# Loading and transposing the second column half of x later at the start of a three-layer block kernel

## The chip, the cores and the metric

The kernel runs on one core of one Trainium2 chip. What is measured is the device time of one execution in microseconds (us); the value given for a kernel is the median of its runs. TensorE (PE) does the matmuls, VectorE (DVE) and ScalarE (ACT) work on tiles, GpSimd (POOL) does small things, and SyncE (SP) issues nearly all DMAs.

## What is computed

The reference runs three transformer layers over x of 256 rows and 1024 columns in f32. Only its first lines matter here: the first layer normalises x and multiplies it by one wide weight matrix, whose columns are the queries, keys and values of a sparse attention, the inputs of an index that picks keys (ki, wi, qi), and the input of a pooling.

```python
def rms_norm(x, g):
    y = x32 * lax.rsqrt(jnp.mean(x32 * x32, axis=-1, keepdims=True) + EPS)
    return (y * g.astype(jnp.float32)).astype(x.dtype)
...
h = rms_norm(x, norm_mix_g[layer])
...
proj = h @ w_in
q, k, v, qi, ki, wi, u = jnp.split(proj, offsets, axis=-1)
...
score = jnp.einsum('bths,bth->bts', rel, wb.astype(jnp.float32)) * IDX_SCALE
_, sel = lax.top_k(score, n_sel)
```

## The kernel before

Every f32 matmul is made of three faster ones: an operand is split into a rounded part (high) and the rest (low), and high times high, high times low and low times high are added up. Weights come in units of at most 128 x 2048 elements, numbered from 0 in the order of their use. SP loads a unit into `raw`, ACT makes `high` of it, DVE (for two units POOL) makes `low`, and PE multiplies. `raw`, `high` and `low` are rings of three slots. SP loads a unit into a slot when `low` of the unit three before is done (`ring_slot_free`). Every engine works through its own list in the order in which the code is written, and semaphores order the engines against each other.

The first layer's weights are units 0 to 7, each covering half of the 1024 rows of the matrix. Units 0 and 2 are the 68 columns of ki and wi (68 KB per DMA, two DMAs each). Units 1 and 3 are 512 columns of k, v and qi (two DMAs of 512 KB each), and they are split in two halves (`split_high_halves`, lines 796 and 798, and `split_low_halves`, lines 1290 and 1293). Units 4 to 7 follow in the same size, split whole (lines 783 and 1277). Units 0 and 1 need columns 0 to 511 of x, units 2 and 3 columns 512 to 1023.

x is used transposed, in eight tiles of 128 columns by 256 rows, numbered kk. SP loads x in four DMAs of 256 KB, row half t and column half q, in the order of `FIRST_ORDER`: (0, 0), (1, 0), (0, 1), (1, 1). PE transposes each quarter with four matmuls against the identity (`first_x_T`, line 2219), 16 in all, tiles 0 to 3 from column half 0 and tiles 4 to 7 from column half 1. A tile is ready when its row half t = 1 is transposed. ACT then writes the rounded part, scaled by the norm's gain (`first_x_high`, line 1061), and DVE the rest (`first_x_low`, line 1618).

PE then runs `index_unit(0)` (unit 0, 12 small matmuls, lines 2238 to 2240, each group of three waiting for its x tile), unit 1 (`wide(U_KVQI, 0)`), `index_unit(1)` (unit 2) and unit 3 (`wide(U_KVQI, 1, mid=index_kw)`). Within `wide_unit` the order for the first half of a matrix is: eight products of `high` for row half 0, then `mid` if one is given, eight for row half 1, then eight with `low`. `index_kw` (line 2247) transposes the result of units 0 and 2 in the middle of unit 3. It needs that result copied from psum by ACT (`kw_copied`, line 1082). On ACT's list that copy stands behind the rest of x, units 2 and 3, the row sums of squares (line 822) and the split of unit 4.

Of the kernel before, what the change touches and what calls it, by code (L numbers as in the profile page):

```python
# [145 lines left out]
def program(nc, x, norm_mix_g, norm_ffn_g, ev_w_in, ev_w_out, ev_q_norm_g, ev_k_norm_g, ev_pool_w,  # L146
# [30 lines left out]
    FIRST_KVQI, U_KVQI = 1, 2  # L177
# [29 lines left out]
    with ExitStack() as ctx:  # L207
# [205 lines left out]
        def bank(b, c0=0, c1=512):  # L413
            return psum[:, b, c0:c1]
# [21 lines left out]
        FIRST_ORDER = ((0, 0), (1, 0), (0, 1), (1, 1))  # L436

        def first_xT_out(kk):

            return bank(FIRST_XT_BANKS[kk], 0, SEQ)  # L440
# [17 lines left out]
        def reads_before(unit):  # L458

            s = chunk_set(unit)  # L460
            earlier = [reads for u, ss, reads in wide_chunks if ss == s and u < unit]
            return earlier[-1] if earlier else []

        def chunk_set(unit):
            return next(s for u, s, _ in wide_chunks if u == unit)
# [53 lines left out]
        def landed_count(n):  # L519

            m = RING_AT[n]
            return 32 * (m // RING + 1) - 16 * sum(1 for u in HALVED if u <= n and u % RING == m % RING)
# [32 lines left out]
        def _(sp):  # L555
            def ring_slot_free(n):
                m = RING_AT[n]
                if m >= RING:
                    sp.wait_ge(low_ready, RING_UNITS[m - RING] + 1)
                return m % RING  # L560

            def load(n):
                r = ring_slot_free(n)
                for k0, cols, src in units[n]:
                    rows = src.shape[0] // P
                    dst = raw[:, r, k0 * cols:(k0 + rows) * cols].rearrange("p (k c) -> p k c", k=rows)
                    done = first_half_in[HALVED.index(n)] if n in HALVED and k0 == 0 else landed[r]
                    sp.dma_start(dst, src.rearrange("(k p) c -> p k c", p=P)).then_inc(done, 16)
# [78 lines left out]

            ARENA_FREE = (U_EOUT + 5, U_FFN[1] + 1, U_WO + 3)

            for t, q in FIRST_ORDER:  # L650
                sp.dma_start(xs[:, t, q * 512:(q + 1) * 512], x[0, t * P:(t + 1) * P, q * 512:(q + 1) * 512]
                             ).then_inc(x_in[t][q], 16)
            def load_consts(first, last, done):

                c0, c1 = CONST_COLS[first][0], sum(CONST_COLS[last])
                sp.dma_start(cst[:, c0:c1], consts[:, c0:c1]).then_inc(done, 16)

            early = U_EOUT
            for n in range(early):
                load(n)  # L660
                if n == U_POOL:
                    load_consts("causal", "keep", masks_in)
                if n == U_Q:
                    load_consts("bands", "bands", bands_in)
                if n == U_Q + 1:
                    load_consts("rope", "rope", rope_in)
            n = early
# [105 lines left out]
        def _(act):  # L773
            def split_high(n):

                if n >= N_UNITS:
                    return
                r = RING_AT[n] % RING
                cols = sum(s.shape[0] // P * c for _, c, s in units[n]) if units[n] else UNIT
                act.wait_ge(landed[r], landed_count(n))  # L780
                if n >= RING:
                    act.wait_ge(unit_used, n - RING + 1)
                nc.scalar.activation(high[:, n % RING, 0:cols], raw[:, r, 0:cols], ACT.Copy).then_inc(high_ready, 1)  # L783
# [274 lines left out]
            def first_x_high(kk):  # L1058

                act.wait_ge(first_xT, kk + 1)  # L1060
                nc.scalar.activation(xh[:, kk, :], first_xT_out(kk), ACT.Copy, scale=first_gain[:, kk:kk + 1]
                                     ).then_inc(first_high, 1)

            first_x_high(0)
            first_x_high(1)
            split_high(0)
            first_x_high(2)
            first_x_high(3)
            split_high_halves(FIRST_KVQI)
# [200 lines left out]
        def _(dve):  # L1270
            def split_low(n):

                if n >= N_UNITS:
                    return
                cols = sum(s.shape[0] // P * c for _, c, s in units[n]) if units[n] else UNIT
                dve.wait_ge(high_ready, n + 1)
                nc.vector.tensor_tensor(low[:, n % RING, 0:cols], raw[:, RING_AT[n] % RING, 0:cols],  # L1277
                                        high[:, n % RING, 0:cols].bitcast(F32), ALU.subtract).then_inc(low_ready, 1)
# [336 lines left out]
            def first_x_low(kk):  # L1615

                dve.wait_ge(first_high, kk + 1)
                nc.vector.scalar_tensor_tensor(out=xl[:, kk, :], in0=first_xT_out(kk), scalar=first_gain[:, kk:kk + 1],
                                               in1=xh[:, kk, :].bitcast(F32), op0=ALU.mult, op1=ALU.subtract
                                               ).then_inc(first_low, 1)  # L1620

            dve.wait_ge(first_gain_T, 1)
            nc.vector.tensor_copy(first_gain[:], bank(FIRST_GAIN_BANK, 0, KD)).then_inc(first_gain_ready, 1)
            dve.wait_ge(first_gain_ready, 1)
            first_x_low(0)
            first_x_low(1)
            split_low(0)
            first_x_low(2)
            first_x_low(3)
            split_low_halves(FIRST_KVQI)  # L1630
# [261 lines left out]
        def _(pe):  # L1892
# [74 lines left out]
            def wide(unit, second, cols=512, xk=None, mid=None):  # L1967

                s = chunk_set(unit)
                wide_unit(FIRST_KVQI if unit + second == U_KVQI else unit + second, second, SETS[s], cols, wide_ready[s], xk=xk, mid=mid,  # L1970
                          free=() if second else reads_before(unit))
# [240 lines left out]
            def first_x_T(t, q):  # L2212

                pe.wait_ge(x_in[t][q], 16)
                if (t, q) == FIRST_ORDER[1]:
                    pe.wait_ge(first_gain_ready, 1)
                for j in range(4):
                    kk = 4 * q + j
                    ins = nc.tensor.transpose(first_xT_out(kk)[:, t * P:(t + 1) * P], xs[:, t, kk * P:(kk + 1) * P], ident)
                    if t:  # L2220
                        ins.then_inc(first_xT, 1)
# [1 line left out]
            pe.wait_ge(ident_in, 16)  # L2223
            pe.wait_ge(first_gain_in, 16)
            nc.tensor.transpose(bank(FIRST_GAIN_BANK, 0, KD), gains[0:KD, 0:P], ident[0:KD, 0:KD]).then_inc(first_gain_T, 1)
            for t, q in FIRST_ORDER:
                first_x_T(t, q)

            def index_unit(second):

                n = 2 * second
                pe.wait_ge(low_ready, n + 1)
                dst = psum[0:KI_COLS, KW_BANK, 0:SEQ]
                for k in range(4):
                    kk = 4 * second + k
                    wh, wl = slot_tile(high, n, k, KI_COLS), slot_tile(low, n, k, KI_COLS)
                    pe.wait_ge(first_low, kk + 1)
                    nc.tensor.matmul(dst, wh, xh[:, kk, :], start=kk == 0, stop=False, skip_group_check=True)
                    nc.tensor.matmul(dst, wl, xh[:, kk, :], start=False, stop=False, skip_group_check=True)
                    ins = nc.tensor.matmul(dst, wh, xl[:, kk, :], start=False, stop=kk == KD - 1, skip_group_check=True)  # L2240
                ins.then_inc(unit_used, 1)
# [7 lines left out]
                ins.then_inc(kw_ready, 1)  # L2249

            index_unit(0)
            wide(U_KVQI, 0)
            index_unit(1)
            wide(U_KVQI, 1, mid=index_kw)

# [268 lines left out]
            for p in range(2):  # L2524
                tall_unit(U_MOBA + p, mh, ml, 2 * p, TALL_ENDS, p == 0, p == 1,
                          mid=(lambda: pe.wait_ge(gates_ready, 8)) if p == 0 else None)
# [39 lines left out]
```

## Time and profile before

| | before |
|---|---|
| median of 3 runs | 959.81 us |
| lowest, highest run | 959.67, 960.73 us |
| profiled execution | 959.3 us, of which the span shown by the trace is 957.5 us |
| PE busy | 947.9 us, 99% of the span |
| DVE, ACT busy | 769.1 us, 574.5 us |
| first PE instruction | at 4.39 us |

PE is busy almost all the time, so the time is PE's work plus the few places where PE has nothing to do. At the beginning, until the first layer's attention, these places depend on when data arrive and on what ACT and DVE have done. The busy time of a matmul in the records overlaps that of the next: the distance from start to start tells the pace.

### The profile page before, as it was taken

How to read it: one execution, taken by the hardware profiler on the slowest of the kernel's cores; microseconds unless marked ns; L12 is line 12 of the kernel's file. 1: busy time of each engine (PE TensorE's matmuls, PEld its weight loads, DVE VectorE, ACT ScalarE, POOL GpSimd, SP SyncE). 2: the span in 40 equal slices, each digit the busy share in tenths (PEclk: the TensorE clock that was granted, in tenths of full speed). 3: DMA queues.
4: the chain of work that ended last, by engine and by line, in shares of the span. 5: the costliest groups of instructions: out<-in, count | busy, mean ns of one | idle time of the engine just before them, and what ended most of it. 6: DMA issues, size and time to landing. Idle time of an engine off the chain costs nothing.

```text
span 957.5 us, 11746 instructions
## 1 busy us (share of the span) xinstructions
PE 947.9 (99%) x4599; PEld 781.4 (82%) x4599; DVE 769.1 (80%) x793; ACT 574.5 (60%) x610; POOL 73.7 (8%) x85
## 2 busy tenths in 40 slices
PE   7999999999999999999999999999999999999998
PEld 6877888888888888888888888888888888888887
DVE  4978999989865777999989885963565779999995
ACT  7556676666655755676666655566344456665672
POOL 3511101101000000101101021000000001101010
PEclk9999999999999999999999999999999999999999
DMA  8645989785464436879786365446435485987751
GB/s 304 258 132 181 269 281 246 183 301 132 142 226 139 158 107 220 242 247 252 205 282 158 123 210 195 154 154 198 153 122 209 157 265 151 312 237 208 253 132 45
DMA packets 125159, 190.07 MB, mean 199 GB/s; under 512 B 7208, under 2 KB 87216, under 8 KB 125104
## 3 DMA queue, kind: packets, MB, share of 16 engines
q1 hardware_dynamic: 110992, 172.73, 53.6%
q0 software_dynamic: 13952, 16.52, 9.8%
q8 instruction: 37, 0.61, 0.2%
q14 instruction: 18, 0.15, 0.0%
q10 hardware_dynamic: 160, 0.07, 0.0%
HBM read 188.24 MB, written 1.05 MB: 198 GB/s over the span
## 4 chain that ended last, share of the span: by engine, by line
PE 94%; DVE 3%; ACT 1%; DMA 1%; issue 1%; POOL 0%; ACTq 0%; SPq 0%; DVEq 0%
PE psum L1903 27%; PE psum L1908 27%; PE psum L1904 27%; PE psum L2019 4%; PE psum L1896 2%; PE psum L1898 2%; PE psum L1897 2%; DVE arena L1683 1%; PE psum L2384 1%; DVE small L1682 1%; PE psum L2036 1%; DMA raw<-in_ev_w_in 1%; PE psum L2415 1%; ACT arena L855 1%; DVE low L1277 1%
## 5 line engine op out<-in xcount | busy, mean ns | idle before, releaser
L1277 DVE TENSOR_TENSOR low<-raw,high 128x2048 fp32r<-128x2048 f32 (+1 forms) x111 | 250.0, 2254 | 94.2 <-ACT high L783 94.1
L783 ACT ACTIVATE high<-raw 128x2048 fp32r<-128x2048 f32 (+1 forms) x113 | 213.6, 1890 | 91.0 <-PE psum L1908 83.9
L1903 PE MATMUL psum<-high,xh 128*128 128x512 f32 x664 | 264.2, 398 | 0.4 <-ACT high L798 0.3
L1904 PE MATMUL psum<-high,xl 128*128 128x512 f32 x664 | 259.0, 390 | 0.0
L788 ACT ACTIVATE high<-arena 128x2048 fp32r<-128x2048 f32 x84 | 161.0, 1917 | 69.1 <-PE psum L1908 64.8
L1283 DVE TENSOR_TENSOR low<-arena,high 128x2048 fp32r<-128x2048 f32 x84 | 191.6, 2287 | 6.0 <-ACT high L788 6.0
L1908 PE MATMUL psum<-low,xh 128*128 128x512 f32 x664 | 172.9, 390 | 0.0
L1903 PEld LDWEIGHTS psum<-high,xh 128*128 128x128 f32 x664 | 124.7, 188 | 27.9 <-issue 1.2
L1908 PEld LDWEIGHTS psum<-low,xh 128*128 128x128 f32 x664 | 124.3, 188 | 26.1 <-issue 0.3
L1904 PEld LDWEIGHTS psum<-high,xl 128*128 128x128 f32 x664 | 124.8, 188 | 24.5
L1903 PE MATMUL psum<-high,mh 128*128 128x512 f32 x248 | 99.2, 400 | 0.0
L1904 PE MATMUL psum<-high,ml 128*128 128x512 f32 x248 | 96.8, 391 | 0.0
L1903 PE MATMUL psum<-high,gh 128*128 128x512 f32 x240 | 93.7, 390 | 0.0
L1904 PE MATMUL psum<-high,gl 128*128 128x512 f32 x240 | 93.4, 389 | 0.0
L1908 PE MATMUL psum<-low,mh 128*128 128x512 f32 x248 | 65.2, 389 | 0.0
L1908 PE MATMUL psum<-low,gh 128*128 128x512 f32 x240 | 59.3, 389 | 0.0
L1903 PEld LDWEIGHTS psum<-high,mh 128*128 128x128 f32 x248 | 46.6, 188 | 10.5 <-ACT xn L938 0.8
L1908 PEld LDWEIGHTS psum<-low,mh 128*128 128x128 f32 x248 | 46.6, 188 | 9.9
L1904 PEld LDWEIGHTS psum<-high,ml 128*128 128x128 f32 x248 | 46.6, 188 | 9.1
L1908 PEld LDWEIGHTS psum<-low,gh 128*128 128x128 f32 x240 | 45.1, 188 | 9.3
L1903 PEld LDWEIGHTS psum<-high,gh 128*128 128x128 f32 x240 | 45.1, 188 | 9.3
L1904 PEld LDWEIGHTS psum<-high,gl 128*128 128x128 f32 x240 | 45.1, 188 | 9.3
(207 smaller groups left out, 1047.3 us busy)
## 6 DMA issues: line engine op xcount, KB each, us to landing
raw<-in_ffn_w SPq DMA_DIRECT2D x68, 512.0 KB, 6.3
arena<-in_ffn_w SPq DMA_DIRECT2D x64, 512.0 KB, 7.1
raw<-in_w_in SPq DMA_DIRECT2D x52, 512.0 KB, 4.6
raw<-in_od_w_qkv SPq DMA_DIRECT2D x24, 512.0 KB, 4.8
raw<-in_w_ffn_down SPq DMA_DIRECT2D x22, 512.0 KB, 6.2
arena<-in_ffn_w POOLq DMA_DIRECT2D x16, 512.0 KB, 7.5
arena<-in_w_ffn_gate SPq DMA_DIRECT2D x16, 512.0 KB, 6.4
arena<-in_w_ffn_up SPq DMA_DIRECT2D x16, 512.0 KB, 7.4
```

The source lines that it names most:

```text
L783: nc.scalar.activation(high[:, n % RING, 0:cols], raw[:, r, 0:cols], ACT.Copy).then_inc(high_ready, 1)
L788: nc.scalar.activation(high[:, n % RING, :], src, ACT.Copy).then_inc(high_ready, 1)
L855: nc.scalar.activation(p, p if a else bank(lb[b], c0, c1), ACT.Exp, scale=-1.0 if a else 1.0, bias=row_max[:, b, t:t + 1], accum_out=row_s ...
L1277: nc.vector.tensor_tensor(low[:, n % RING, 0:cols], raw[:, RING_AT[n] % RING, 0:cols], high[:, n % RING, 0:cols].bitcast(F32), ALU.subtrac ...
L1283: nc.vector.tensor_tensor(low[:, n % RING, :], src, high[:, n % RING, :].bitcast(F32), ALU.subtract).then_inc(low_ready, 1)
L1896: nc.tensor.matmul(out, sh, wh, start=start, stop=False, skip_group_check=True)
L1897: nc.tensor.matmul(out, sh, wl, start=False, stop=False, skip_group_check=True)
L1898: return nc.tensor.matmul(out, sl, wh, start=False, stop=stop, skip_group_check=True)
L1903: nc.tensor.matmul(out, sh, wh, start=start, stop=False, skip_group_check=True)
L1904: nc.tensor.matmul(out, sl, wh, start=False, stop=False, skip_group_check=True)
L1908: return nc.tensor.matmul(out, sh, slot_tile(low, n, k, cols)[:, c0:c1], start=False, stop=stop, skip_group_check=True)
L2019: ins = nc.tensor.transpose(bank(dst_bank, j * P, (j + 1) * P), src, ident)
```

## The change

SP issues the two DMAs of column half 0 of x, the four of units 0 and 1, and only then the two of column half 1. PE transposes column half 0 ahead of `index_unit(0)`, as before, and column half 1 as the `mid` of unit 1, which means behind the eight products of `high` for row half 0. On ACT and DVE the split of unit 0 moves from behind x tile 1 to ahead of x tile 0. Nothing else changes; the number of instructions of each kind is the same.

```diff
-            for t, q in FIRST_ORDER:
+            def load_x(t, q):
                 sp.dma_start(xs[:, t, q * 512:(q + 1) * 512], x[0, t * P:(t + 1) * P, q * 512:(q + 1) * 512]
                              ).then_inc(x_in[t][q], 16)
...
+            for t, q in FIRST_ORDER[:2]:
+                load_x(t, q)
             for n in range(early):
                 load(n)
+                if n == FIRST_KVQI:
+                    for t, q in FIRST_ORDER[2:]:
+                        load_x(t, q)
...
+            split_high(0)
             first_x_high(0)
             first_x_high(1)
-            split_high(0)
...
+            split_low(0)
             first_x_low(0)
             first_x_low(1)
-            split_low(0)
...
-            for t, q in FIRST_ORDER:
+            for t, q in FIRST_ORDER[:2]:
                 first_x_T(t, q)
+
+            def second_x_T():
+                for t, q in FIRST_ORDER[2:]:
+                    first_x_T(t, q)
...
             index_unit(0)
-            wide(U_KVQI, 0)
+            wide(U_KVQI, 0, mid=second_x_T)
             index_unit(1)
             wide(U_KVQI, 1, mid=index_kw)
```

On ACT the list before begins as follows, from the first x tile (line 1061) to the copy of the index result (line 1082). `raw` 128x272 is unit 0 or 2, `raw` 128x1024 a half of unit 1 or 3, and `raw` 128x2048 unit 4.

```order
L1061 ACTIVATE xh<-psum,first_gain 128x256 x2
L783 ACTIVATE high<-raw 128x272
L1061 ACTIVATE xh<-psum,first_gain 128x256 x2
L796 ACTIVATE high<-raw 128x1024
L798 ACTIVATE high<-raw 128x1024
L1061 ACTIVATE xh<-psum,first_gain 128x256 x4
L783 ACTIVATE high<-raw 128x272
```

The same place of ACT's list after the change:

```order
L789 ACTIVATE high<-raw 128x272
L1067 ACTIVATE xh<-psum,first_gain 128x256 x4
L802 ACTIVATE high<-raw 128x1024
L804 ACTIVATE high<-raw 128x1024
L1067 ACTIVATE xh<-psum,first_gain 128x256 x4
L789 ACTIVATE high<-raw 128x272
```

Unit 0 now stands ahead of the first four x tiles; the second four still stand between unit 1 and unit 2. Their rows are the same on both lists, but what they wait for comes from another place of PE's list.

On PE, the list before from the transpose of the gain on (`xs` are the transposes of x, 68x256 the first three matmuls of the index unit):

```order
L2225 MATMUL psum<-cst,gains 128x8
L2219 MATMUL psum<-cst,xs 128x128 x16
L2238 MATMUL psum<-xh,high 68x256
L2239 MATMUL psum<-xh,low 68x256
L2240 MATMUL psum<-xl,high 68x256
```

All sixteen transposes stand ahead of the index unit. After the change eight do, and the other eight stand in unit 1, between its last pair of products for row half 0 and the first pairs for row half 1:

```order
L1909 MATMUL psum<-high,xh 128x512
L1910 MATMUL psum<-high,xl 128x512
L2225 MATMUL psum<-cst,xs 128x128 x8
L1909 MATMUL psum<-high,xh 128x512
L1910 MATMUL psum<-high,xl 128x512
```

So eight of the sixteen transposes moved behind the index unit and the first eight products of unit 1.

## Rows read from the trace of the kernel before

**Rows 1.** The page: busy time of each engine, and the chain's shares.

```profile
PE 947.9 (99%) x4599; PEld 781.4 (82%) x4599; DVE 769.1 (80%) x793; ACT 574.5 (60%) x610; POOL 73.7 (8%) x85
PE 94%; DVE 3%; ACT 1%; DMA 1%; issue 1%; POOL 0%; ACTq 0%; SPq 0%; DVEq 0%
```

**Rows 2.** The chain of work, 0 to 30 us: start, length, what.

```profile
7.88 0.37 SPq L568
...
8.29 5.50 DMA raw<-in_ev_w_in
...
17.38 1.91 ACT high L783
19.28 0.28 ACT arena L1082
...
19.60 0.34 PE psum L2247 x2
```

**Rows 3.** ACT in order of time: start, length, what, [idle before, released by].

```profile
5.93 0.84 ACT L1061 ACTIVATE xh<-psum,first_gain 128x256 fp32r<-128x256 f32 x2 [2.87 <-PE psum L2219]
6.95 0.43 ACT L783 ACTIVATE high<-raw 128x272 fp32r<-128x272 f32 x1 [0.18 <-DMA raw<-in_ev_w_in]
9.73 1.06 ACT L798 ACTIVATE high<-raw 128x1024 fp32r<-128x1024 f32 x1 [0.42 <-DMA raw<-in_ev_w_in]
10.69 1.56 ACT L1061 ACTIVATE xh<-psum,first_gain 128x256 fp32r<-128x256 f32 x4
12.12 0.45 ACT L783 ACTIVATE high<-raw 128x272 fp32r<-128x272 f32 x1
12.52 1.06 ACT L796 ACTIVATE high<-raw 128x1024 fp32r<-128x1024 f32 x1
13.81 1.06 ACT L798 ACTIVATE high<-raw 128x1024 fp32r<-128x1024 f32 x1 [0.23 <-DMA raw<-in_ev_w_in]
14.78 0.29 ACT L1077 ACTIVATE identr<-cst 128x128 fp32r<-128x128 f32 x1
19.19 0.36 ACT L1082 ACTIVATE arena<-psum 68x256 f32<-68x256 f32 x1
```

**Rows 4.** PE in order of time, same columns.

```profile
4.56 3.39 PE L2219 MATMUL psum<-cst,xs 128*128 128x128 f32 x16
7.91 0.33 PE L2238 MATMUL psum<-xh,high 128*68 128x256 f32 x1
8.08 0.28 PE L2239 MATMUL psum<-xh,low 128*68 128x256 f32 x1
9.25 0.28 PE L2240 MATMUL psum<-xl,high 128*68 128x256 f32 x1
9.37 0.49 PE L1903 MATMUL psum<-high,xh 128*128 128x512 f32 x1
10.84 0.50 PE L1903 MATMUL psum<-high,xh 128*128 128x512 f32 x1 [0.29 <-ACT high L798]
11.87 0.40 PE L1903 MATMUL psum<-high,xh 128*128 128x512 f32 x1
19.60 0.34 PE L2247 MATMUL psum<-cst,arena 68*128 68x68 f32 x2 [0.67 <-ACT arena L1082]
```

**Rows 5.** DMAs issued at 3.05, 4.07 and 2.10 us: KB, us to landing.

```profile
raw<-in_ev_w_in SPq DMA_DIRECT2D x1, 68.0 KB, 3.9
...
raw<-in_ev_w_in SPq DMA_DIRECT2D x1, 512.0 KB, 5.6
...
xs<-in_x SPq DMA_DIRECT2D x1, 256.0 KB, 4.4
```

**Rows 6.** PE in stretches: busy, granted clock, DMA share, GB/s.

```profile
4.40:7.40 3.00, 3.00 (x15) 1.00 1.04 348
25.30:25.87 0.57, 0.57 (x8) 1.00 1.07 393
```

**Rows 7.** PE transposes at two places, in order of time.

```profile
7.39 0.56 PE L2219 MATMUL psum<-cst,xs 128*128 128x128 f32 x3
...
25.30 0.82 PE L2019 MATMUL psum<-cst,arena 128*128 128x128 f32 x6
25.87 0.47 PE L1903 MATMUL psum<-high,xh 128*128 128x512 f32 x1
```

**Rows 8.** DVE in order of time: first rests of x, later the index.

```profile
6.52 0.88 DVE L1618 SCALAR_TENSOR_TENSOR xl<-psum,first_gain,xh 128x256 fp32r<-128x256 f32 x2 [1.68 <-ACT xh L1061]
11.96 1.65 DVE L1618 SCALAR_TENSOR_TENSOR xl<-psum,first_gain,xh 128x256 fp32r<-128x256 f32 x4
31.18 1.12 DVE L1676 SCALAR_TENSOR_TENSOR arena<-arena,small,cst 128x128 f32<-128x128 f32 x1 [0.75 <-ACT arena L1101]
```

## The prediction

> **What bounds the kernel now.** The page comes first: PE is busy for 947.9 us, 99% of the span, and 94% of the chain lies on it [rows 1]. Only a change of PE's idle time can show, and the change touches only the first 20 us. So I read the chain of that stretch next [rows 2]. The reader should see that it leaves PE early. It goes over SP's issue of unit 3 at 7.88 and its DMA of 5.50 us to 13.8, and then over ACT's list: the split of unit 4 at 17.38, the copy of the index result at 19.28, and PE's `index_kw` at 19.60. ACT's own timeline says the same from its side [rows 3]. From 13.81, where it had waited 0.23 us for unit 3, it works without a gap until the copy at 19.19. PE's timeline shows the price: 0.67 us of idle time before 19.60, released by that copy [rows 4]. Behind it PE runs dense, then the index scores go to ACT and to DVE's long top-k, which starts at 31.18 on a wait for ACT [rows 8]. I found no wait for a DMA on the chain between 19.60 and 31.18. So a shift of the copy on ACT moves the rest of the kernel by about as much, and **ACT's arrival at line 1082 is what counts**, not PE's arrival at unit 1.
>
> The sum is made against the profiled execution, 959.3 us (span 957.5 and 1.8 around it). The median of the runs is 959.81, 0.5 above it; a shift found in the trace is added to the median.
>
> **The loads.** Column half 1 of x is 2 x 256 KB. At the 348 GB/s of the stretch in which it is moved [rows 6] that is 1.5 us of queue, and the DMA share there is 1.04, so the queues are full and order decides. Unit 0 landed at 3.05 + 3.9 = 6.95 and will land near 5.45. The second half of unit 1 landed at 4.07 + 5.6 = 9.67 and will land near 8.2. Column half 1 landed at 2.10 + 4.4 = 6.5 and takes the place where unit 1 ended, 9.7 [rows 5]. Units 2 and 3 have the same bytes ahead of them as before, so unit 3 lands at 13.8 again. SP can issue unit 3 earlier, since `low` of unit 0 is done earlier, but that buys nothing while the queues are full. The two x issues that stand between units 1 and 2 take the place that two others gave up.
>
> **ACT up to unit 1.** The split of unit 0 (0.43 us) fits in front of the first x tile: 5.45 to 5.88, in time ACT spent idle, since the first transposed tile releases it at 5.93 as before [rows 3]. If unit 0 lands later than 5.5, the difference is added to everything below. Four x tiles take 12.12 - 10.69 = 1.43 us, so unit 1's first half starts at 7.36. Each half takes 14.78 - 13.81 = 0.97 us from start to start and 1.06 to its end, so the second half starts at 8.33 and ends at 9.39. Before, it started at 9.73, after a wait of 0.42 for its DMA. This is a gain of 1.4 us on ACT, and it is the visible half of the change.
>
> **PE up to the transposes.** The first rest of x is done by DVE near 6.52 + 0.44 = 6.96 (half of the 0.88 of a pair) and the fourth at 6.52 + 1.65 = 8.17 [rows 8]. `index_unit(0)` runs behind them and ends at 8.17 + 3 x 0.12 = 8.5, the 0.12 from (9.25 - 7.91) / 11 [rows 4]. Before it ended near 9.37. Unit 1's third pair of products waits for ACT's second half and starts at 9.42 (10.84 before). Four products take 11.87 - 10.84 = 1.03 us, so the moved transposes start at 10.45. Column half 1, there at 9.7, is hidden with 0.75 us to spare; without that cover, each us of lateness is a us of time.
>
> **What the move costs.** The x tiles 4 to 7 stand on ACT's list directly behind unit 1, and behind them are units 2, 3, the squares, unit 4 and the copy. Before, their transposes had long been done, and ACT took them at 10.69 without a wait [rows 3]. Now ACT, free at 9.39, waits for PE. The first tile is ready after five transposes. Before that took 5.93 - 4.56 = 1.37 us, at (7.39 - 4.56) / 13 = 0.22 us each, so 0.3 us of it is the way from PE to ACT. Six later transposes take 25.87 - 25.30 = 0.57 us, 0.1 each [rows 7]. At this pace tile 4 reaches ACT at 10.45 + 0.5 + 0.3 = 11.25, **0.56 us later than before**. The wait is 1.86 us on ACT, with DVE idle behind it.
>
> From there the list runs as before: tiles to 12.68, unit 2 to 13.08, unit 3's halves at 13.08 and 14.05 (it landed at 13.8, so the wait of about 0.32 against the 0.97 pace is gone), and the copy 19.19 - 13.81 = 5.38 later, at 19.43. That is **+0.24 us**. PE itself goes on from unit 1's first half at 10.45 + 0.8 = 11.25 where it was at 11.87. It is 0.6 us ahead, and gives that back in front of `index_kw`, whose wait grows from 0.67 to about 1.5 us.
>
> **The pace of the transposes** is what the rows before don't show for the new place. PE works at two paces at the start: 0.22 us per transpose until about 7.4 and 0.1 later. The granted clock in the profile reads 1.00 in both stretches, its 2.4 GHz level [rows 6], so that column does not show it. PE had been busy from 4.39 on when the pace changed. Now it stops at 4.56 + 8 x 0.22 = 6.3 until about 7.0, and works with small gaps until 8.5. Before, a late change of pace cost nothing, because ACT was ahead of PE by then. Now ACT waits for PE, and the pace is on the path. Lower end: full pace from about 8.5, +0.24. Upper end: the whole index unit at half pace, 12 x 0.24 = 2.9 us from 7.0 to 9.9. Then eight products of 0.23 ((11.87 - 10.84) / 4 = 0.26 with its start, so 8 x 0.23 + 0.1 = 1.95) to 11.85, tile 4 at 12.65, the copy at 20.83: +1.6. I take +0.7. It is nearer to the lower end, because in the only row there is the full pace was there by 7.5.
>
> The Trainium skill speaks against the change at this point. Its page "TensorE: Matmul & The Clock Gate", Part 1, says that "the default state is throttled, and activity releases the throttle", so that a pause in the first microseconds would put the release off. The trace agrees that PE begins at half pace (0.22 us against 0.1). No run shown here has a pause in that place, so whether the pause puts it off is not shown. By that rule the result is the upper end above, or the second rival below.
>
> **The rivals.** (1) *PE's lead comes through.* If the wait before `index_kw` were not ACT's, PE's lead of 0.6 us would reach the end: 959.2. Against it: the row names line 1082 as the releaser, and ACT has no gap before it from 13.81 on. Chance 0.05. (2) *The half pace lasts into unit 1.* The place is PE between 8.5 and 13. The eight products then cost 0.46 each, 3.7 us from 9.9 to 13.6, and the five transposes 1.4, tile 4 comes at 15.0, the copy at 23.2: +4.0, so 963.8. It decides (more than 1.9 us slower) when the full pace comes later than about 10.5. For it: the pause at 6.3. Against it: PE is dense from 7.0 on in that case. Chance 0.06. (3) *The shift is swallowed*, by a slack between 19.6 and the top-k that I read as none, or the second half of x lands as early as needed and the pace is full: no difference, 959.8. Chance 0.15. (4) *Column half 1 lands late*, behind the many small packets of units 0 and 2. At 11.5 in place of 9.7 the wait would be 1.05 us more: 961.1. Chance 0.06, and inside the range. What is left, 0.68, is the forecast of a shift between +0.2 and +1.6 us.
>
> **How the numbers follow.** Forecast 959.81 + 0.7 = 960.5. The range goes from rival 1 (959.2) to the upper end of the pace plus half the spread of the runs, 959.81 + 1.6 + 0.5 = 961.9. About 0.2% of the time, 1.9 us, is what a measurement of this kernel can tell from no change. Forecast and rivals 1, 3 and 4 all lie within it, rival 2 mostly not. Faster by more than 0.2% would need a gain three times as large as PE's whole lead: 0.02. Slower by more than that is rival 2 and a corner of the forecast: 0.07. Same: 0.91.
>
> **What would show it.** In the changed profile ACT should start unit 0 before the first x tile, near 5.5, start unit 1's halves near 7.4 and 8.3, then be idle for 1.9 us or more, released by PE's transposes, and start x tile 4 at 11.2 to 12.7. Column half 1 should land before 10.4. PE's wait before `index_kw` should be over 1 us, and that instruction should start at 19.8 to 21.2 instead of 19.60. The same shift should stand at the first row of the top-k (31.18 before). The prediction is wrong if ACT shows no wait at tile 4, if `index_kw` starts before 19.5, or if the shift at 19.6 is not found again at 31.

## The result, and the profile after

| | before | changed |
|---|---|---|
| median (19 runs each) | 959.89 us | 961.74 us |
| lowest, highest run | 959.39, 962.4 us | 960.51, 962.74 us |
| profiled execution, span | 959.3 us, 957.5 us | 961.89 us, 959.9 us |

The ratio of changed to before is 1.0017, with a 95% interval from 1.0011 to 1.0023, that is 1.1 to 2.2 us. The median of the changed kernel is 1.85 us higher; +0.7 was forecast. It lies inside the stated range (959.2 to 961.9), close to its upper end, and the interval reaches a little beyond 0.2%. The runs of the changed kernel lie further apart than most of those of before.

ACT's timeline of the changed kernel answers to [rows 3]:

```profile
6.10 0.43 ACT L789 ACTIVATE high<-raw 128x272 fp32r<-128x272 f32 x1 [3.04 <-DMA raw<-in_ev_w_in]
6.44 1.55 ACT L1067 ACTIVATE xh<-psum,first_gain 128x256 fp32r<-128x256 f32 x4
7.86 1.07 ACT L802 ACTIVATE high<-raw 128x1024 fp32r<-128x1024 f32 x1
8.87 1.06 ACT L804 ACTIVATE high<-raw 128x1024 fp32r<-128x1024 f32 x1
13.63 1.57 ACT L1067 ACTIVATE xh<-psum,first_gain 128x256 fp32r<-128x256 f32 x4 [3.70 <-PE psum L2225]
...
21.62 0.36 ACT L1088 ACTIVATE arena<-psum 68x256 f32<-68x256 f32 x1
```

Unit 1 is done at 9.93 instead of 10.79. Then ACT stands still for 3.70 us, released by PE's transposes, and x tile 4 comes at 13.63 instead of 10.69. The copy of the index result comes at 21.62 instead of 19.19.

PE's timeline answers to [rows 4]:

```profile
4.57 1.97 PE L2225 MATMUL psum<-cst,xs 128*128 128x128 f32 x8
7.62 0.45 PE L2248 MATMUL psum<-xh,high 128*68 128x256 f32 x1 [1.08 <-DVE xl L1624]
...
9.79 0.41 PE L2249 MATMUL psum<-xh,low 128*68 128x256 f32 x1
10.00 0.41 PE L2250 MATMUL psum<-xl,high 128*68 128x256 f32 x1
10.22 0.63 PE L1909 MATMUL psum<-high,xh 128*128 128x512 f32 x1
10.64 0.63 PE L1910 MATMUL psum<-high,xl 128*128 128x512 f32 x1
...
11.92 0.43 PE L1909 MATMUL psum<-high,xh 128*128 128x512 f32 x1
12.19 0.40 PE L1910 MATMUL psum<-high,xl 128*128 128x512 f32 x1
...
12.89 1.03 PE L2225 MATMUL psum<-cst,xs 128*128 128x128 f32 x8
...
22.03 0.34 PE L2257 MATMUL psum<-cst,arena 68*128 68x68 f32 x2 [1.21 <-ACT arena L1088]
```

The index unit's matmuls start 0.21 us apart, all twelve of them; before it was 0.12. The first four products of unit 1 start 0.43 us apart. Only from about 11.9 on is the distance 0.22 to 0.27. So the half pace lasted through the index unit and half of the eight products, and the transposes came at 12.89. In front of `index_kw` PE waits 1.21 us (0.67 before), and it starts 2.43 us later.

The first row of the top-k on DVE answers to the last of [rows 8]:

```profile
33.61 1.52 DVE L1682 SCALAR_TENSOR_TENSOR arena<-arena,small,cst 128x128 f32<-128x128 f32 x1 [1.10 <-ACT arena L1107]
```

It started at 31.18 before, so here too the shift is 2.43. The two profiled executions differ by 961.89 - 959.3 = 2.59 us. Nearly all of the loss arises before `index_kw` and is carried to the end. The profile of before is a short execution, 0.6 us below the median of its kernel, so the difference of the profiles is larger than that of the medians.

Two stretches of PE (busy, granted clock, DMA share, GB/s) show what the pace cannot be read from, and how the queues moved while unit 0 was under way:

```profile
4.00:5.00 1.00, 0.60 (x3) 1.00 0.90 170
...
13.00:14.00 1.00, 1.00 (x11) 1.00 0.86 268
```

The granted clock is 1.00, the 2.4 GHz level, in the stretch of half pace and in that of full pace. In the first one the queues move 170 GB/s at a DMA share of 0.90. Unit 0's small pieces are under way there. In the kernel before the same stretch moves 369 GB/s. That the small pieces make it slow is likely, but not shown by itself.

The DMAs issued at 2.11 (second piece of unit 0) and 4.15 us (last piece of x) answer to [rows 5]:

```profile
raw<-in_ev_w_in SPq DMA_DIRECT2D x1, 68.0 KB, 4.0
...
xs<-in_x SPq DMA_DIRECT2D x1, 256.0 KB, 6.0
```

Unit 0 landed at 6.11 and column half 1 at 10.15, long before PE wanted it at 12.89.

### The profile page after: what moved, and what is told of

Read it like the earlier page. It is cut to its first block, busy times and chain, and to the rows that moved or that the text cites. A ratio compares the mean times of both kernels' runs of the same rounds, so it can differ in the third digit from the quotient of the medians.

```text
span 959.9 us, 11746 instructions
## 1 busy us (share of the span) xinstructions
PE 949.0 (99%) x4599; PEld 782.5 (82%) x4599; DVE 768.9 (80%) x793; ACT 573.8 (60%) x610; POOL 73.9 (8%) x85
## 4 chain that ended last, share of the span: by engine, by line
PE 94%; DVE 3%; ACT 1%; issue 0%; DMA 0%; POOL 0%; SPq 0%; DVEq 0%; ACTq 0%
PE psum L1909 27%; PE psum L1910 27%; PE psum L1914 27%; PE psum L2025 4%; PE psum L1902 2%; PE psum L1904 2%; PE psum L1903 2%; DVE arena L1689 1%; PE psum L2394 1%; DVE small L1688 1%; PE psum L2042 1%; PE psum L2425 1%; ACT arena L861 1%; DVE low L1283 1%; PE psum L2066 0%
## 5 line engine op out<-in xcount | busy, mean ns | idle before, releaser
L1909 PEld LDWEIGHTS psum<-high,mh 128*128 128x128 f32 x248 | 46.6, 188 | 10.5 <-ACT xn L944 0.8
```

The lines of the kernel that those rows point to most:

```text
L1909: nc.tensor.matmul(out, sh, wh, start=start, stop=False, skip_group_check=True)
```

## The experiments

Each time is the median of the runs, and each ratio compares them with runs of the kernel before taken beside them (medians 959.84 to 959.90).

**A second profile of each kernel.** Both kernels stay as they are.

> The changed kernel once more, for a second profile. Theory A says that the moment at which PE's pace doubles differs between executions, and that its time follows it: in the first profile it was near 11.9 us, with x tile 4 at 13.63 on ACT, the index transposes at 22.03 and 961.89 us. Another moment here, and tile 4, the index transposes and the time shifted by the same amount, would show it. Rival: the same moment within 0.3 us, so that the moment is a property of the program.

It took 960.28 us, less than any of the 19 runs of the result. PE's and ACT's rows:

```profile
7.13 0.45 PE L2248 MATMUL psum<-xh,high 128*68 128x256 f32 x1 [0.54 <-DVE xl L1624]
...
9.72 0.39 PE L1909 MATMUL psum<-high,xh 128*128 128x512 f32 x1
9.96 0.40 PE L1910 MATMUL psum<-high,xl 128*128 128x512 f32 x1
...
20.71 0.34 PE L2257 MATMUL psum<-cst,arena 68*128 68x68 f32 x2 [1.19 <-ACT arena L1088]
```

```profile
5.61 0.43 ACT L789 ACTIVATE high<-raw 128x272 fp32r<-128x272 f32 x1 [2.54 <-DMA raw<-in_ev_w_in]
...
12.31 1.57 ACT L1067 ACTIVATE xh<-psum,first_gain 128x256 fp32r<-128x256 f32 x4 [2.23 <-PE psum L2225]
```

This execution has the half pace through the index unit, but unit 1 runs at full pace from its first product. Tile 4 and `index_kw` come 1.32 us earlier than in the first profile, and the whole execution is 1.61 us shorter. The sources can be separated: unit 0 came 0.49 earlier on ACT (5.61 against 6.10), and the rest, 0.83, lies between the start of the index unit and tile 4, which is the pace. The remaining 0.29 of the 1.61 arises behind `index_kw`, and its cause is not shown. The moment is not a property of the program.

> The kernel before once more, for a second profile. Theory A: whatever the moment at which the pace doubles (7.4 in the first profile), x tile 4 starts on ACT near 10.7 and the index transposes near 19.6, since ACT is ahead of PE there; the time is within 0.6 of 959.8. Rival: a later moment shows in the time here as well.

It took 960.92 us. PE's and ACT's rows:

```profile
9.98 0.36 PE L2238 MATMUL psum<-xh,high 128*68 128x256 f32 x1
10.19 0.28 PE L2239 MATMUL psum<-xh,low 128*68 128x256 f32 x1
10.30 0.28 PE L2240 MATMUL psum<-xl,high 128*68 128x256 f32 x1
...
21.25 0.34 PE L2247 MATMUL psum<-cst,arena 68*128 68x68 f32 x2 [1.91 <-ACT arena L1082]
```

```profile
10.97 1.55 ACT L1061 ACTIVATE xh<-psum,first_gain 128x256 fp32r<-128x256 f32 x4
...
14.30 1.06 ACT L796 ACTIVATE high<-raw 128x1024 fp32r<-128x1024 f32 x1 [1.47 <-DMA raw<-in_ev_w_in]
```

Here the pace doubles near 10.2, not at 7.4, though PE is busy without a pause from 4.42 on. Tile 4 still starts at 10.97. The 0.28 against [rows 3] come from unit 1, whose second half started at 10.01 after a wait for its DMA. So the late pace does not reach ACT in this execution of the kernel before. The execution is long for another reason, which I had not expected: unit 3 landed late, ACT waited 1.47 us for its first half, and `index_kw` came at 21.25. The time missed the 0.6 that I had allowed.

**The place of the transposes alone.** The kernel before, with

```diff
-            for t, q in FIRST_ORDER:
+            for t, q in FIRST_ORDER[:2]:
                 first_x_T(t, q)
...
-            wide(U_KVQI, 0)
+            wide(U_KVQI, 0, mid=second_x_T)
```

> The kernel before with only the place of the second eight transposes changed: in the middle of unit 1, with the loads and the splits as before. Theory A (the place on PE and the pace cost, the loads don't): PE pauses from 6.3 to 7.9, the pace stays at half well into unit 1, tile 4 reaches ACT near 13.5, index transposes near 22: 961.7, like the changed kernel. Rival (the loss comes from the changed loads): 960.0.

962.32 us (8 runs, ratio 1.0026, interval 1.0015 to 1.0037). ACT and PE:

```profile
14.65 1.57 ACT L1061 ACTIVATE xh<-psum,first_gain 128x256 fp32r<-128x256 f32 x4 [3.94 <-PE psum L2219]
```

```profile
23.05 0.34 PE L2251 MATMUL psum<-cst,arena 68*128 68x68 f32 x2 [1.20 <-ACT arena L1082]
```

With the old loads and the old splits the wait on ACT is about the same, and the loss is no smaller than that of the whole change (the intervals overlap). So the changed loads are not needed for the loss, and the rival falls. All eight products ran at half pace in this profile, and the full pace came near 13.9.

**The loads alone.** The kernel before, with the `load_x` lines of the diff only.

> The kernel before with only the order of the loads changed: column half 1 of x behind unit 1, all sixteen transposes still ahead of the index unit. Column half 1 lands near 10.15. Theory A: PE stands still from 6.3 until about 9.5, finishes the transposes near 11, tile 4 reaches ACT near 10.7 to 11.3, nearly as before, but PE itself is late: index unit from 11 to 12.5 (full pace) or 13.6 (half pace), unit 1 to 18, the index transposes near 21 to 22. So PE's own work is the path, not ACT: 961 to 962.5. Rival (only ACT's wait at tile 4 costs): 960.0, since that tile comes in time.

962.49 us (7 runs, ratio 1.0028, 1.0017 to 1.0038). PE:

```profile
10.11 1.97 PE L2224 MATMUL psum<-cst,xs 128*128 128x128 f32 x8 [3.58 <-DMA xs<-in_x]
...
22.97 0.29 PE L2252 MATMUL psum<-cst,arena 68*128 68x68 f32 x2
```

As expected, PE itself is late here: it stands still for 3.58 us until x lands, and has no wait in front of `index_kw`. Tile 4 came to ACT at 11.47. So the later load of x calls for later transposes; each of the two alone costs about 2.5 us.

**The order of the splits alone.** The kernel before, with unit 0 split ahead of tile 0 on ACT and DVE.

> The kernel before with only the order on ACT and DVE changed: the split of unit 0 ahead of x tile 0. Unit 0 lands at 6.95 there, so ACT starts x tile 0 at 7.28 instead of 5.93, unit 1's halves at 8.7 and 9.7 as before. Theory A: nothing on the path moves, 959.9 within 0.3, index transposes at 19.6. Rival (this swap carries the loss): above 961.

959.88 us (11 runs, ratio 1.0, 0.9992 to 1.0009), `index_kw` at 19.48. This part costs nothing that shows: the interval allows less than 1 us either way.

**The transposes ahead of unit 1.** The changed kernel, with

```diff
             index_unit(0)
-            wide(U_KVQI, 0, mid=second_x_T)
+            second_x_T()
+            wide(U_KVQI, 0)
```

> The changed kernel with the second eight transposes directly behind the index unit, ahead of unit 1 rather than in its middle. Theory A (ACT waits because the transposes stand behind eight products): PE starts them near 10.2 (column half 1 landed at 10.15), tile 4 reaches ACT near 11.6 instead of 13.63, the copy comes near 19.6, and PE is then the later one at 20.65: about 1.3 us won, 960.4. Rival (the loads alone hold ACT back): tile 4 near 13.6 again, 961.7.

959.85 us (11 runs, ratio 1.0001, 0.9992 to 1.0009). ACT and PE:

```profile
11.47 1.57 ACT L1067 ACTIVATE xh<-psum,first_gain 128x256 fp32r<-128x256 f32 x4 [0.78 <-PE psum L2225]
```

```profile
10.34 1.43 PE L2225 MATMUL psum<-cst,xs 128*128 128x128 f32 x8 [0.45 <-DMA xs<-in_x]
...
20.32 0.29 PE L2257 MATMUL psum<-cst,arena 68*128 68x68 f32 x2
```

Tile 4 reached ACT at 11.47, the copy came at 19.47, and PE, at 20.32, no longer waits for it. The gain against the changed kernel is 1.9 us, more than the 1.3 expected. The eight products in front of the transposes were the loss: with them gone the kernel is as fast as before, and no faster. (In this profile `index_kw` is 0.72 later than in [rows 4], and its execution, 959.93, 0.6 longer than that short one; the medians do not differ.) The index unit ran at half pace from end to end in this profile too, so the late pace by itself did not cost anything of this size; it did where the products stand ahead of the transposes.

**The pause filled.** The changed kernel, with

```diff
+            for _ in range(6):
+                nc.tensor.transpose(bank(6, 256, 384), xs[:, 0, 0:P], ident)
             index_unit(0)
```

> The changed kernel with six more transposes of x tile 0 into an unused part of PSUM, between the first eight transposes and the index unit. Their result is not used. They fill PE's pause of 1.08 us (6.54 to 7.62 in the profile of the changed kernel). Theory A (the pause puts off the full pace, and ACT waits for PE): the pace rises near 7.5 as in the kernel before, tile 4 reaches ACT near 11.8 instead of 13.63, the index transposes start near 20.2 instead of 22.03, and about 1.8 us of the 1.85 are won against the changed kernel: near 960. Rival B (the pace rises when it will, whatever PE does): pace near 11.9 again, tile 4 at 13.6 or later, 961.7 or more. Rival C (the place of the transposes costs, not the pace): pace rises early, yet the time stays near 961.5.

960.32 us (11 runs, 959.51 to 960.84; ratio 1.0003, 0.9994 to 1.0012). PE:

```profile
6.46 1.49 PE L2262 MATMUL psum<-cst,xs 128*128 128x128 f32 x6
...
9.88 0.35 PE L2249 MATMUL psum<-xh,low 128*68 128x256 f32 x1
10.07 0.29 PE L2250 MATMUL psum<-xl,high 128*68 128x256 f32 x1
...
12.04 1.03 PE L2225 MATMUL psum<-cst,xs 128*128 128x128 f32 x8
...
21.19 0.34 PE L2257 MATMUL psum<-cst,arena 68*128 68x68 f32 x2 [1.21 <-ACT arena L1088]
```

The median is 1.4 us below the changed kernel, of 1.8 expected, and there is no run above 960.84. But the profile, which fell on the slowest of the 11 runs, shows the pace doubling near 10.0 although the pause is gone, not near 7.5 as theory A said. Tile 4 came at 12.79 there and `index_kw` at 21.19, between the two profiles without the filling. So the filled kernel is faster than the changed one, which speaks against rival B. That this comes from an earlier pace is not shown.

**The squares into ACT's wait.** The changed kernel, with the identity copy and the two `row_squares` moved on ACT ahead of `first_x_high(4)`.

> The changed kernel with the identity copy and the two row sums of squares on ACT moved from behind unit 3 to ahead of x tile 4, into ACT's wait of 3.70 us. Theory A (the path goes over ACT's list, which waits at tile 4): the squares run from about 10.2 to 12.6, everything behind tile 4 up to the index copy comes 2.5 us earlier (19.1 instead of 21.62), and PE, which reaches that place at 20.65, has no wait left: about 1.3 us less than the changed kernel, 960.4. Rival (ACT is not on the path, PE's late pace alone is): index transposes at 22.0 again, 961.7.

961.17 us (12 runs, 960.63 to 964.19; ratio 1.0019, 1.001 to 1.0027), 0.6 less than the changed kernel instead of 1.3, and by the intervals not told apart from it. PE, ACT and POOL in the profiled execution (964.19, the longest of the 12):

```profile
19.44 0.29 PE L2257 MATMUL psum<-cst,arena 68*128 68x68 f32 x2
```

```profile
25.14 1.91 ACT L789 ACTIVATE high<-raw 128x2048 fp32r<-128x2048 f32 x1 [4.38 <-DMA raw<-in_ev_w_in]
30.41 1.91 ACT L789 ACTIVATE high<-raw 128x2048 fp32r<-128x2048 f32 x1 [1.90 <-DMA raw<-in_ev_w_in]
```

```profile
18.25 0.62 POOL L727 DMA_DIRECT2D arena<-in_ev_pool_scale  x1
18.82 0.83 POOL L728 DMA_DIRECT2D poolw<-in_ev_pool_w  x1
19.59 0.59 POOL L697 DMA_DIRECT2D gains<-in_norm_ffn_g  x1
```

`index_kw` came at 19.44 without a wait, so PE no longer depends on ACT's list up to there. It came 2.59 us earlier than in the first profile of the changed kernel: 1.21 of them are the wait that is gone, and the rest is PE itself, whose pace doubled near 8.8 here. In this execution the gain was more than given back at units 5 and 6, for which ACT waits 4.38 and 1.90 us. POOL issues 1 MB of its own loads when the squares are done, and these issues moved from 25.12 in the changed kernel to 18.25. There they come close behind units 5 and 6, which SP issues from 15.49 on. That the loads collide is argued from the order of the issues and not shown; I did not run the kernel with POOL's loads held back.

**The copy earlier, in the kernel before:**

```diff
-            split_high(4)
             act.wait_ge(unit_used, 3)
             nc.scalar.activation(e_kw, psum[0:KI_COLS, KW_BANK, 0:SEQ], ACT.Copy).then_inc(kw_copied, 1)
+            split_high(4)
```

> The kernel before with one thing moved on ACT: the copy of the index result ahead of the split of unit 4 instead of behind it. Theory A (PE's wait before the index transposes is ACT's list): the copy comes near 17.4 instead of 19.19, PE has no wait at 18.76, and 0.8 us are won: 959.1. Rival (the wait is not on the path, or comes back behind, at unit 4 whose split starts 0.4 later or at unit 5): 959.9.

959.02 us against 959.84 (11 runs, 958.75 to 960.26; ratio 0.9995, 0.9986 to 1.0004). The medians moved as expected, but the interval does not exclude no change. PE:

```profile
18.90 0.29 PE L2247 MATMUL psum<-cst,arena 68*128 68x68 f32 x2
25.43 0.66 PE L2019 MATMUL psum<-cst,arena 128*128 128x128 f32 x4 [0.48 <-ACT arena L1095]
```

PE's wait in front of `index_kw` is gone, and 0.48 us of waiting come back at 25.43, behind ACT's wait of 1.02 us for unit 5. This execution (960.01) was one of the longer ones; the top-k started at 31.16, nearly as before.

**Both repairs, in the changed kernel:** the squares moved as above and the copy ahead of `split_high(4)`.

> The changed kernel with both repairs: identity copy and squares ahead of x tile 4, and the copy of the index result ahead of the split of unit 4. Theory A: ACT is no longer late at the index transposes, and what is left is PE's own work with its pace: PE reaches them at 20.65 (pace rising near 11.9) or near 18.8 (rising near 8.5), so 960.4 on average with a spread of some 1.5 us between runs. Rival: as the changed kernel with the squares moved alone.

960.89 us (11 runs, ratio 1.0012, 1.0003 to 1.0021), against 960.4 expected. ACT:

```profile
29.81 1.92 ACT L789 ACTIVATE high<-raw 128x2048 fp32r<-128x2048 f32 x1 [3.23 <-DMA raw<-in_ev_w_in]
```

In this profile (961.07) `index_kw` is at 21.21 without a wait, with all eight products of unit 1 at half pace, and ACT waits 3.23 us for unit 6. The top-k starts at 33.97, later than in the first profile of the changed kernel (33.61), though `index_kw` came 0.82 earlier. So the gain is lost behind `index_kw` in this execution as well, which is an ordinary one. By this profile the limits left are PE's pace and, as with the squares alone, the late landing of a unit.

**The pause filled and the copy earlier, in the changed kernel.**

> The changed kernel with two additions: the six filling transposes in PE's pause, and on ACT the copy of the index result ahead of the split of unit 4. Theory A: with the filled pause PE reaches the index transposes at 18.8 to 19.9, depending on when the pace doubles, and ACT's copy (near 19.0 at the tile 4 time of the filled run, 12.8) does not hold it any more. So 959.1 to 960, about 0.9 less than the filled kernel alone. Rival: the rest of the loss is in the loads (units 5 and 6 landing late), 960.3 again.

959.61 us (11 runs, 958.66 to 960.76; ratio 0.9998, 0.999 to 1.0007), 0.7 less than with the filled pause alone, of 0.9 expected; the intervals overlap. `index_kw` started at 19.55 without a wait. With both additions the changed kernel stands where the kernel before stands without any.

**The copy earlier and the masks later, in the kernel before.** `load_consts("causal", "keep", masks_in)` is issued behind unit 5.

> The kernel before with the copy of the index result ahead of the split of unit 4, and the 448 KB of masks loaded behind unit 5 instead of behind unit 4. In the profile with the copy alone ACT waits 1.02 us for unit 5 at 22.0, and PE 0.48 at 25.43 because of it. At 390 GB/s the masks are 1.2 us of queue. Theory A (unit 5's landing is the next limit): unit 5 lands near 20.8, both waits go, and 0.4 to 0.5 us more are won: 958.5. Rival (something else holds PE by then, unit 6 or the masks, needed near 31): 959.0.

959.54 us (11 runs, 958.86 to 959.91; ratio 0.9994, 0.9985 to 1.0003). In its profile ACT's wait for unit 5 is gone and the top-k starts at 30.57, 0.6 earlier than in [rows 8], but the median does not follow: 958.5 was expected. The next wait in that profile is 0.91 us of ACT for unit 6. What takes the gain back is open.

## Why the prediction was right, and where its sizes were off

- *ACT's arrival at the copy counts, not PE's lead at unit 1.* Right. ACT gains 0.9 us up to the end of unit 1 (9.93 against 10.79; 1.4 was forecast), PE none that lasts; the shift of 2.43 us at `index_kw` is found again at the top-k.
- *The loads.* The order was right, the rate was not. Unit 0 was put at 5.45 and landed at 6.11 and about 5.6 in the two profiles. I took 348 GB/s over the whole stretch, and the microsecond from 4.00 to 5.00, with unit 0's small pieces, moved 170. In the second profile it moved 182, and unit 0 landed only 0.15 late, so this rate is not the whole reason. Column half 1 was put at 9.7 and landed at 10.15; it is hidden as predicted.
- *The wait at tile 4.* The mechanism was right, its size wrong: 1.86 us at full pace was the lower end, 3.70 and 2.23 were measured.
- *The pace.* This is the term that was mis-sized. I took +0.7, nearer to the lower end, because in the only profile the full pace was there by 7.5. In the two profiles of the changed kernel it came near 11.9 and 9.7, and in that of before in a second execution near 10.2. One row of one execution was no ground to lean on. The upper end, half pace through the index unit, is the second profile, and it was priced too high: +1.6 in the sum, +1.11 at `index_kw` (20.71 against 19.60). The first profile lies beyond it, half way into rival 2, with +2.43. The point I had named for rival 2, 10.5, was passed in that execution, and tile 4 (13.63) and `index_kw` (22.03) came later than the latest times I had named for them, 12.7 and 21.2. The lower end, +0.24, rests on a full pace by about 8.5, which no profile of the changed kernel shows.
- *Luck.* By its time the first profile (961.89) stands for the ordinary execution, since the median is 961.74; the second is below all 19 runs. So the ordinary shift is above the +0.2 to +1.6 that had 0.68 of the chance, and its condition is that of rival 2, which had 0.06. That the median still fell inside the range is owed to the 0.5 us added for the spread of the runs, and to only half of the products running at half pace. The direction and the path were foreseen; this part was luck.
- *The skill's rule.* The page "TensorE: Matmul & The Clock Gate" of the Trainium skill, Part 1, calls the throttled state the default, released by activity. All profiles agree that PE begins at half pace. That the pause alone puts the release off is not shown: the second profile of before has no pause and a late pace as well, and with the pause filled the pace still came near 10.0.
- *The other rivals.* PE's lead did not come through (1.21 us of wait in front of `index_kw`), the shift was not swallowed, and column half 1 was not late.
- *The sign and the size.* No change beyond 0.2% had a chance of 0.91, most of it for a loss; 1.85 us is at the edge of it.

The spread of the changed kernel's runs fits the same cause, though only two of them are profiled: what used to be cover (ACT ahead of PE) became a dependence on PE's first microseconds, which differ between executions.

## What to carry to other kernels

Before a producer is moved back on one engine, look at the list of its consumer: everything behind the consuming instruction there waits too, even what has nothing to do with it. Eight products ahead of eight transposes made ACT wait 2.23 and 3.70 us in two executions and cost the kernel 1.85, and putting the transposes ahead of the products gave it all back. At the start of a kernel, keep the engines that need PE's first results independent of its pace, and take both paces into the sum.

## What the hardware showed that I had not expected

The moment at which PE's pace doubles differs between executions of the same program by microseconds: near 7.4 and 10.2 in the kernel before, near 11.9 and 9.7 in the changed one. The granted clock reads 1.00, the 2.4 GHz level, in all of these stretches, so the pace has to be read from the distances between matmuls. Over all profiles the moment lies between 7.4 and 10.2 where PE had no pause of 0.5 us or more ahead of the index unit, and between 8.8 and 14.0 where it had one. A pause goes with a later moment here, but the two ranges overlap, and what sets the moment stays open.

In the kernel before, unit 3 was issued at 7.88 and 7.84 in the two profiles, and the first half landed 4.6 and 6.4 us later. That alone moved `index_kw` by 1.65 us, as against 2.43 and 1.11 in the two profiles of the changed kernel. Why it landed later stays open.
